# Two layers of a decoder trunk on eight cores: value tiles ahead of key panels in the first block, and four reorders

## The chip, the cores and the metric

The kernel runs as one program on the 8 cores of a Trainium2 chip. The metric is the device time of the slowest core in microseconds, the median of several runs. Engines go by the names of the profile: PE (TensorE), DVE (VectorE), ACT (ScalarE), POOL (GpSimd) and SP (SyncE, which issues most loads). Cores 0 to 3 lie on one die, 4 to 7 on the other.

## What is computed

One layer with three sub-layers on a residual stream of 2048 tokens by 1024 channels in fp32: a mixer (causal pooling beside a four-head mLSTM with a matrix memory), cross-attention into 256 memory tokens, and a SwiGLU feed-forward layer.

```python
h = rmsnorm(x, g_mix_pre)
proj = h @ w_in                                  # pool | q | k | v | o | gates
pool_out = pool_mixer(proj[..., :OFF_Q], w_pool, pool_scale)
qk = silu(causal_depthwise_conv(proj[..., OFF_Q:OFF_V], conv_qk))
gates = proj[..., OFF_GATE:] + b_gate            # 4 input gates, 4 forget gates
hm = mlstm_heads(q, k, v, gates[..., :H], gates[..., H:])   # log_sigmoid of the forget gates inside
m_out = headwise_rms(hm) * mlstm_norm_g * sigmoid(o)
x = x + rmsnorm(concatenate([pool_out, m_out]) @ w_out, g_mix_post)
x = x + rmsnorm(cross_attention(rmsnorm(x, g_xattn_pre), rmsnorm(mem, g_mem), wq, wk, wv, wo), g_xattn_post)
x = x + rmsnorm((silu(h @ w_gate) * (h @ w_up)) @ w_down, g_ffn_post)       # h = rmsnorm(x, g_ffn_pre)
```

## The kernel before

**Split over cores.** Each core owns 256 tokens (`OWN`) and computes them to the end. The memory of the mLSTM runs over all tokens ahead of them, so each core goes through a window of 2048 tokens that ends with its own, in four blocks of 512 (`BLOCKS`, `BLK`), and for each block it makes the values and gates (`values`, 4 tiles of 128 tokens) and the keys (`keys`, one panel of 512 tokens for each of 4 heads). Core 2's program is the same as core 7's; only its data differ.

**Products in three parts.** Every fp32 operand is split into a rounded part (hi, made by ACT) and the remainder (lo, made by DVE). A product is three matmuls: hi by hi, and twice hi by lo (`three`, L414 to 418; `value_step`, L420 to 429, where each of the three is one matmul of 264 columns and one of 256, since the value and gate columns lie in two banks).

**Loads.** All weights and the window go through one ring of four buffers (`raw`) in the order of the list `STREAM`. SP issues load n when load n-4 has been split (`split_done`) and, for x, squared. ACT and DVE walk the same list with `advance(to)`; the number is a place in `STREAM`. The first two loads, w_v0 and x0, come in halves (`first_units`: semaphores `first_hi`, `first_lo`). In the first block a load of values (w_v), one of x and one of keys (w_k) each hold two of the eight k-steps of the contraction. x0 to x3 are the block's four loads of x. A w_k load takes a quarter of the rows for all heads, so that its runs in memory are 1 KB long.

**The start.** `first_panels` (L443 to 460) goes through the four triples as they come: value tiles 0 and 1 for two k-steps, then key panels 0, 1 and 2 for the same two. Then come the spread of the row scales, value tiles 2 and 3, and key panel 3. PSUM has eight banks: value tiles use two each (`v_bank`), key panels one each (`k_bank`), and the sums of squares and their spread take `M0` and `M1` (6 and 7). The sums of squares of block 0 are matmuls against ones (`sum_squares`); ACT makes a first estimate (`guess`), DVE a Newton step (`newton`), and PE spreads the scales over a row (`spread_rs`). ACT takes the values out of PSUM (`keep_values`, which needs the row scales), DVE the keys (`key_panel`: scaling, then four taps of the convolution, `convolve`; ACT applies silu in `silu_panel`).

**Gates.** `log_gates` on DVE and `soft_gates` on ACT take the logarithm of the gates of a block, PE turns them into rows (`turn_gates`), DVE scans them (`weigh`), ACT makes the weights (`decay_weights`), PE turns them back into columns (`turn_columns`).

**Later places that the change touches.** After the last block, keys and queries of the own tokens are finished on DVE. Then `spread_neg` puts a row statistic into banks `M0` and `M1`; DVE reads it for the four heads' arguments (`probs`, L1508 to 1513) and ACT makes four exponentials of it (`q_in`, L1081 to 1085, `q_fade`). PE's memory keys (`memory_keys`, L666) overwrite these banks and so wait for `q_fade`; two matmul groups later `outputs` waits for DVE's `weights`. At the feed-forward layer's start the normalised rows are turned (`turn_rows`), rounded by ACT (`split_rows`, `h_hi`), DVE makes the remainders (`low_rows`, `h_lo`), and the first gate panel waits for these in two halves (L872). The row scales of that layer are spread (`spread_rx(1)`) in the middle of the second panel.

The order of work on each engine is what the program writes out; there is no scheduler. A wait holds up all that is behind it on its engine. In the program:

## Time and profile before

| | |
|---|---|
| median of 3 runs | 607.59 us (605.9 to 608.51) |
| profiled execution, its own time | 606.65 us |
| its span on the slowest core (core 2) | 604.8 us |
| spans of the eight cores | 600.3 to 604.8 us |
| mean granted clock of PE | 0.997 to 0.999 |
| PE busy on core 2 | 586.3 us (97%), 3924 matmuls |
| DVE, ACT busy | 422.6 us (70%), 297.4 us (49%) |
| DMA | 81.71 MB, mean 135 GB/s |

A timeline row gives the start, the duration, engine, line, operation, output and inputs, and in brackets how long the engine stood idle before it and what released it. Matmuls overlap: the step from one to the next is the difference of their starts, and their durations are longer.

### The profile page before, as it was taken

What the parts mean: (1) busy time and instruction counts of PE and PEld (TensorE: products, weight loads), DVE (VectorE), ACT (ScalarE), POOL (GpSimd) and SP (SyncE); (2) the same over time, 40 slices, a digit from 0 to 9 for tenths busy, and PEclk for the clock granted to TensorE, in tenths of its full rate; (3) what the DMA queues carried; (4) which work ended last, traced back from release to release, by engine and by line L of the source; (5) the groups of instructions that cost most, each with busy time, mean ns of one, the idle gap of its engine ahead of it and who ended that gap; (6) DMA issues with size and microseconds to landing.
All of it is one profiled execution on the core that took longest, in us unless ns stands there. A gap on an engine that the chain in (4) does not pass through costs nothing.

```text
span 604.8 us, 9882 instructions; the slowest of 8 cores (600.3 to 604.8 us)
## 1 busy us (share of the span) xinstructions
PE 586.3 (97%) x3924; PEld 536.6 (89%) x3924; DVE 422.6 (70%) x711; ACT 297.4 (49%) x502; POOL 8.1 (1%) x24
## 2 busy tenths in 40 slices
PE   3999999999999999999999999999999999999995
PEld 3899998899899888979889988878999999999994
DVE  2839967926763599988799786778666556665665
ACT  4729552355253344447465564557444444434343
POOL 1000000000000001000000000000000000000000
PEclk9999999999999999999999999999999999999999
DMA  7732120012012103529646634623666565556411
GB/s 206 229 126 89 55 103 36 2 56 83 1 36 70 36 35 122 173 77 280 235 164 215 215 127 155 190 90 135 212 212 198 184 190 194 175 186 197 175 70 69
DMA packets 24588, 81.71 MB, mean 135 GB/s; under 512 B 2720, under 2 KB 4768, under 8 KB 24544
## 3 DMA queue, kind: packets, MB, share of 16 engines
q1 hardware_dynamic: 23136, 76.59, 38.6%
q0 software_dynamic: 1264, 4.46, 2.3%
q8 instruction: 31, 0.51, 0.3%
q14 instruction: 13, 0.11, 0.1%
q10 hardware_dynamic: 144, 0.05, 0.0%
HBM read 80.04 MB, written 1.05 MB: 134 GB/s over the span
## 4 chain that ended last, share of the span: by engine, by line
PE 90%; DVE 6%; DMA 2%; ACT 1%; issue 1%; SPq 0%; DVEq 0%; ACTq 0%
PE ps L416 23%; PE ps L418 22%; PE ps L417 22%; PE ps L427 8%; PE ps L428 7%; PE ps L502 2%; DMA raw<-in_w_k 2%; DVE conv L1376 1%; PE ps L488 1%; PE ps L525 1%; DVE v_slots L1252 1%; DVE w_slots L1252 1%; PE ps L848 1%; PE ps L513 1%; PE ps L729 1%
## 5 line engine op out<-in xcount | busy, mean ns | idle before, releaser
L1252 DVE TENSOR_TENSOR w_slots<-raw,w_slots 128x1024 fp32r<-128x1024 f32 x58 | 69.5, 1221 | 25.7 <-ACT w_slots L915 25.5
L1252 DVE TENSOR_TENSOR v_slots<-raw,v_slots 128x1024 fp32r<-128x1024 f32 (+1 forms) x59 | 70.7, 1223 | 23.6 <-ACT v_slots L915 23.4
L915 ACT ACTIVATE w_slots<-raw 128x1024 fp32r<-128x1024 f32 x58 | 59.2, 1047 | 6.0 <-DMA raw<-in_wq 3.0
L416 PE MATMUL ps<-turned,w_slots 128*128 128x256 f32 x216 | 61.2, 283 | 0.9 <-DVE turned L1631 0.9
L915 ACT ACTIVATE v_slots<-raw 128x1024 fp32r<-128x1024 f32 (+1 forms) x59 | 60.2, 1051 | 2.6 <-DMA raw<-in_w_v 1.4
L418 PE MATMUL ps<-turned,w_slots 128*128 128x256 f32 x216 | 61.1, 283 | 0.0
L417 PE MATMUL ps<-turned,w_slots 128*128 128x256 f32 x216 | 61.1, 283 | 0.0
L417 PE MATMUL ps<-turned,v_slots 128*128 128x256 f32 x200 | 56.0, 280 | 0.0
L418 PE MATMUL ps<-turned,v_slots 128*128 128x256 f32 x200 | 56.0, 280 | 0.0
L416 PE MATMUL ps<-turned,v_slots 128*128 128x256 f32 x200 | 55.9, 280 | 0.0
L427 PE MATMUL ps<-v_slots,late_slots 128*128 128x264 f32 x192 | 47.0, 287 | 0.0
L428 PE MATMUL ps<-v_slots,late_slots 128*128 128x256 f32 x192 | 46.5, 281 | 0.0
L416 PEld LDWEIGHTS ps<-turned,w_slots 128*128 128x128 f32 x216 | 41.4, 192 | 1.6 <-issue 1.1
L417 PEld LDWEIGHTS ps<-turned,w_slots 128*128 128x128 f32 x216 | 41.4, 192 | 0.4
L418 PEld LDWEIGHTS ps<-turned,w_slots 128*128 128x128 f32 x216 | 41.4, 192 | 0.0
L417 PEld LDWEIGHTS ps<-turned,v_slots 128*128 128x128 f32 x200 | 37.6, 188 | 0.4
L416 PEld LDWEIGHTS ps<-turned,v_slots 128*128 128x128 f32 x200 | 37.6, 188 | 0.4
L418 PEld LDWEIGHTS ps<-turned,v_slots 128*128 128x128 f32 x200 | 37.9, 190 | 0.0
L1376 DVE SCALAR_TENSOR_TENSOR conv<-u,columns,conv 128x512 f32<-128x512 f32 x48 | 36.1, 752 | 1.7
L427 PEld LDWEIGHTS ps<-v_slots,late_slots 128*128 128x128 f32 x192 | 36.2, 188 | 0.3 <-issue 0.3
L428 PEld LDWEIGHTS ps<-v_slots,late_slots 128*128 128x128 f32 x192 | 36.2, 188 | 0.0
L416 PE MATMUL ps<-late_slots,w_slots 128*128 128x512 f32 (+1 forms) x96 | 35.4, 369 | 0.0
(326 smaller groups left out, 1535.4 us busy)
## 6 DMA issues: line engine op xcount, KB each, us to landing
raw<-in_w_gate SPq DMA_DIRECT2D x22, 512.0 KB, 3.2
raw<-in_w_up SPq DMA_DIRECT2D x22, 512.0 KB, 4.5
raw<-in_w_down SPq DMA_DIRECT2D x22, 512.0 KB, 4.0
raw<-in_x SPq DMA_DIRECT2D x15, 512.0 KB, 3.9
raw<-in_wk SPq DMA_DIRECT2D x8, 512.0 KB, 3.6
raw<-in_w_out SPq DMA_DIRECT2D x8, 512.0 KB, 5.5
raw<-in_wq SPq DMA_DIRECT2D x8, 512.0 KB, 4.2
raw<-in_wv SPq DMA_DIRECT2D x8, 512.0 KB, 4.2
```

What stands on the lines that cost most here:

```text
L416: nc.tensor.matmul(out, w[0], x[0], start=start, stop=False)
L417: nc.tensor.matmul(out, w[0], x[1], start=False, stop=False)
L418: return nc.tensor.matmul(out, w[1], x[0], start=False, stop=stop)
L427: nc.tensor.matmul(ps[:, bank, 0:VA], x[xl], w[wl][:, 0:VA], start=begin, stop=end)
L428: ins = nc.tensor.matmul(ps[:, bank + 1, 0:VW - VA], x[xl], w[wl][:, VA:VW], start=begin, stop=end)
L488: ins = nc.tensor.transpose(ps[:, bank, h * P:(h + 1) * P], k_t[:, h, i * P:(i + 1) * P], ident[:])
L502: ins = nc.tensor.matmul(out, kn[:, i % 2, h], vn[:, v_slot(n), h], start=i == 0 and h % 2 == 0, stop=i == tiles - 1 and h % 2 == 1)
L513: ins = nc.tensor.matmul(ps[:, ss_bank(n), i:i + 1], square_space[:, 0, i * P:(i + 1) * P], ones[:], start=True, stop=True)
L525: ins = nc.tensor.matmul(ps[:, M1, i * P:(i + 1) * P], col.to_broadcast([P, P]), ident[:], start=True, stop=True)
L915: ins = nc.scalar.activation(hi, data, ACT.Copy)
L1252: ins = nc.vector.tensor_tensor(lo, data, hi.bitcast(F32), ALU.subtract)
L1376: ins = nc.vector.scalar_tensor_tensor(to, tap(c), taps[:, panel, c:c + 1], to, ALU.mult, ALU.add)
```

## The change

1. **First block.** The loads come in the order w_v0, x0, w_v1, x1, w_v2, x2, w_v3, x3, and then the four w_k, each of which is one head's whole panel now (as the weights of later panels are). `first_values` makes all four value tiles at once, in eight banks, and starts with the products of rounded parts, for which it waits on ACT alone. Then the four key panels follow one by one; the first waits for tile 0's eviction. The sums of squares go into the last four columns of bank 1, behind value tile 0, and the spread of the row scales into the middle of key panel 0.
2. **Gates' log of block 0** moves on DVE ahead of the first key panel, on ACT behind the four kept tiles, and `turn_gates(0)` on PE ahead of value tile 1 of block 1. The squares' sum of block 1 is asked for two k-steps later and waits for the third key panel's eviction.
3. **Last block.** The first tap of key panels 2 and 3 is ACT's (`first_key_tap`), as it already was for the queries, and DVE splits a weight load in the meantime.
4. **Memory keys.** ACT makes the exponentials of `q_in` earlier; DVE's four arguments wait for them, and PE waits for DVE's arguments instead.
5. **Feed-forward start.** The first gate panel makes all products with rounded rows first (`gate_high_first`, waits for `h_hi`), and those with remainders then (`h_lo`). The spread of the row scales comes after the second panel.

The numbers of `advance` on ACT and DVE follow the new order of the loads.

```diff
 for kk in range(4):
-    STREAM += [("w_v", kk), ("x", kk), ("w_k", kk)]
+    STREAM += [("w_v", kk), ("x", kk)]
+STREAM += [("w_k", j) for j in range(4)]
...
-        v_bank = lambda n: VB + 2 * (n % 2)
-        k_bank = lambda n: M0 if n == 2 else KB + n % 2
-        ss_bank = lambda n: (M1, KB, M0, M0, M0)[n]
+        v_bank = lambda n: (KB, M0, VB, VB + 2)[n] if n < BT else VB + 2 * (n % 2)
+        k_bank = lambda n: KB + n % 2
+        ss_bank = lambda n: (KB + 1, KB, M0, M0, M0)[n]
+        ss_at = lambda n: BANK - BT if n == 0 else 0
...
+            def value_term(i, k, x_low, w_low, end=False):
+
+                bank, begin = v_bank(i), k == 0 and x_low == 0 and w_low == 0
...
+            def first_values():
+
+                for k in range(2):
+                    pe.wait_ge(first_hi, 2 * k + 2)
+                    for i in range(BT):
+                        value_term(i, k, 0, 0)
+                    pe.wait_ge(first_lo, 2 * k + 1)
+                    for i in range(BT):
+                        value_term(i, k, 0, 1)
+                    pe.wait_ge(first_lo, 2 * k + 2)
+                    for i in range(BT):
+                        value_term(i, k, 1, 0)
+                for k in range(2, KT - 2):
+                    ready(AT["x", k // 2])
+                    for i in range(BT):
+                        value_step(0, i, k)
+                ready(AT["x", 3])
+                for i in range(BT):
+                    value_step(0, i, KT - 2)
+                    if i == 0:
                         sum_squares(0)
+                    value_step(0, i, KT - 1).then_inc(v_done, 1)
...
             def keys(b, h):
 
                 n = HEADS * b + h
-                pe.wait_ge(k_out, n - 1)
+                if n < 2:
+
+                    pe.wait_ge(v_out, 1)
+                else:
+                    pe.wait_ge(k_out, n - 1)
+                if b == 0:
+                    ready(AT["w_k", h])
...
+                    if n == 0 and k == KT // 2:
+                        spread_rs(0)
...
-            first_panels()
-            spread_rs(0)
-            values(0, 2)
-            values(0, 3)
-            keys(0, 3)
+            first_values()
+            for h in range(HEADS):
+                keys(0, h)
...
-                    pe.wait_ge(q_fade, 1)
+                    pe.wait_ge(args_ready, HEADS)
...
+            def gate_high_first(s, out):
+
+                for k in range(KT):
+                    if k % 4 == 0:
+                        pe.wait_ge(h_hi, 7 + k // 4)
+                    for low in range(2):
+                        nc.tensor.matmul(out, panel_w(s, k)[low], turned[:, 0, k], start=k == 0 and low == 0, stop=False)
+                for k in range(KT):
+                    if k % 4 == 0:
+                        pe.wait_ge(h_lo, 7 + k // 4)
+                    ins = nc.tensor.matmul(out, panel_w(s, k)[0], turned[:, 1, k], start=False, stop=k == KT - 1)
...
+            def first_key_tap(h):
+
+                n = HEADS * LAST + h
+                act.wait_ge(silu_done, n - 1)
+                act.wait_ge(k_out, n + 1)
+                nc.scalar.activation(conv[:, n % 2], u[:, HALO - CONV + 1:HALO - CONV + 1 + BLK], ACT.Copy,
+                                     scale=taps[:, HEADS + h, 0:1]).then_inc(tap_ready, 1)
...
             first_units()
             square(1)
-            advance(12)
+            advance(10)
             guess(0)
             keep_values(0, 0)
+            advance(11)
+            keep_values(0, 1)
+            advance(12)
+            keep_values(0, 2)
+            keep_values(0, 3)
+            soft_gates(0)
             spread_out(0)
...
-            dve.wait_ge(neg_spread, HEADS)
+            dve.wait_ge(q_fade, 1)
```

How the order of instructions changes, at three places. On PE, the start of the program, where `first_lo` and `lo_ready` come from DVE and `first_hi` from ACT; before:

```order
L427 MATMUL ps<-v_slots,x_slots 128x264 [waits first_lo,consts]
L428 MATMUL ps<-v_slots,x_slots 128x256
...
L427 MATMUL ps<-v_slots,x_slots 128x264 [waits first_lo]
L428 MATMUL ps<-v_slots,x_slots 128x256
...
L416 MATMUL ps<-x_slots,w_slots 128x512 [waits lo_ready]
L417 MATMUL ps<-x_slots,w_slots 128x512
L418 MATMUL ps<-x_slots,w_slots 128x512
...
L427 MATMUL ps<-v_slots,x_slots 128x264 [waits lo_ready]
```

After:

```order
L448 MATMUL ps<-v_slots,x_slots 128x264 [waits first_hi,consts]
L449 MATMUL ps<-v_slots,x_slots 128x256
...
L448 MATMUL ps<-v_slots,x_slots 128x264 [waits first_lo]
L449 MATMUL ps<-v_slots,x_slots 128x256
...
L448 MATMUL ps<-v_slots,x_slots 128x264 [waits first_hi]
L449 MATMUL ps<-v_slots,x_slots 128x256
...
L424 MATMUL ps<-v_slots,x_slots 128x264 [waits lo_ready]
L425 MATMUL ps<-v_slots,x_slots 128x256
```

Before, 24 value matmuls stand ahead of the wait for w_k0; now 48 stand ahead of the wait for x1 (`lo_ready`), and no key matmul among them.

On ACT, around the first estimate of the row scales (`rs_y`), where `vn` are the kept values and `ld0` to `ld3` the landed loads; before:

```order
L915 ACTIVATE w_slots<-raw 128x4x256 [waits ld3]
L112 ACTIVATE rs_y<-ps 128x4 [waits ss_done]
L113 ACTIVATE rs_y<-rs_y 128x4 [waits act_own]
L962 ACTIVATE vn<-ps,rs 128x2x128 [waits rs_ready,v_done]
L962 ACTIVATE vn<-ps,rs 128x2x128
L968 ACTIVATE gates<-ps,rs 128x8
L949 ACTIVATE rs_rows<-ps 128x512 [waits rs_spread]
```

After:

```order
L951 ACTIVATE w_slots<-raw 128x1024 [waits ld1]
L113 ACTIVATE rs_y<-ps 128x4 [waits v_done,ss_done]
L114 ACTIVATE rs_y<-rs_y 128x4 [waits act_own]
L1002 ACTIVATE vn<-ps,rs 128x2x128 [waits rs_ready,v_done]
L1002 ACTIVATE vn<-ps,rs 128x2x128
L1008 ACTIVATE gates<-ps,rs 128x8
L951 ACTIVATE w_slots<-raw 128x1024 [waits ld2]
L1002 ACTIVATE vn<-ps,rs 128x2x128 [waits rs_ready,v_done]
L1002 ACTIVATE vn<-ps,rs 128x2x128
L1008 ACTIVATE gates<-ps,rs 128x8
```

The last two w_k loads are split behind the estimate, between the kept tiles. On PE, the end of the turned rows and the first gate panel; before:

```order
L729 MATMUL ps<-ident,kn 128x128 [waits h_ready]
...
L416 MATMUL ps<-turned,w_slots 128x256 [waits h_lo,lo_ready]
...
L416 MATMUL ps<-turned,w_slots 128x256 [waits h_lo]
...
L720 MATMUL ps<-ident,row_stat 128x128 [waits rx_ready]
L720 MATMUL ps<-ident,row_stat 128x128
```

After:

```order
L752 MATMUL ps<-ident,kn 128x128 [waits h_ready]
...
L893 MATMUL ps<-turned,w_slots 128x256 [waits h_hi,lo_ready]
...
L893 MATMUL ps<-turned,w_slots 128x256 [waits h_hi]
...
L897 MATMUL ps<-turned,w_slots 128x256 [waits h_lo]
...
L897 MATMUL ps<-turned,w_slots 128x256 [waits h_lo]
...
L743 MATMUL ps<-ident,row_stat 128x128 [waits rx_ready]
```

Sixteen matmuls with rounded rows stand ahead of the first wait for a remainder, and the spread (`row_stat`) stands 12 matmuls later.

## Rows read from the trace of the kernel before

**Rows 1.** Spans and granted clock of the two slowest cores.

```profile
core 2: 604.8 us, clock 0.998
...
core 7: 604.2 us, clock 0.997
```

**Rows 2.** Waits of PE on core 2: total us, times, longest.

```profile
PE ps L427 <- DVE x_slots L1284: 7.9, 2, 6.9
PE ps L416 <- DVE w_slots L1252: 1.9, 1, 1.9
PE ps L416 <- DVE turned L1631: 0.9, 1, 0.9
PE ps L416 <- ACT spare L1083: 0.6, 1, 0.6
PE ps L720 <- DVE row_stat L130: 0.4, 1, 0.4
PE ps L416 <- DVE u L1452: 0.2, 1, 0.2
```

**Rows 3.** Timeline of PE on core 2 in block 0, and block 1's first product.

```profile
6.94 0.56 PE L427 MATMUL ps<-v_slots,x_slots 128*128 128x264 f32 x1 [6.94 <-DVE x_slots L1284]
...
7.51 0.42 PE L427 MATMUL ps<-v_slots,x_slots 128*128 128x264 f32 x1
...
7.94 0.42 PE L427 MATMUL ps<-v_slots,x_slots 128*128 128x264 f32 x1
...
19.20 0.40 PE L418 MATMUL ps<-x_slots,w_slots 128*128 128x512 f32 x1
...
21.51 0.28 PE L427 MATMUL ps<-v_slots,x_slots 128*128 128x264 f32 x1
...
21.75 0.28 PE L427 MATMUL ps<-v_slots,x_slots 128*128 128x264 f32 x1
...
61.30 0.36 PE L427 MATMUL ps<-v_slots,late_slots 128*128 128x264 f32 x1
```

**Rows 4.** Timeline of PE on core 6: first product, block 1's first product.

```profile
9.18 0.56 PE L427 MATMUL ps<-v_slots,x_slots 128*128 128x264 f32 x1 [9.18 <-DVE x_slots L1284]
...
58.35 0.36 PE L427 MATMUL ps<-v_slots,late_slots 128*128 128x264 f32 x1
```

**Rows 5.** Timeline of core 7: PE's same two, and ACT's fourth load.

```profile
8.66 0.56 PE L427 MATMUL ps<-v_slots,x_slots 128*128 128x264 f32 x1 [8.66 <-DVE x_slots L1284]
...
59.55 0.36 PE L427 MATMUL ps<-v_slots,late_slots 128*128 128x264 f32 x1
...
13.44 1.08 ACT L915 ACTIVATE v_slots<-raw 128x1040 fp32r<-128x1040 f32 x1
```

**Rows 6.** Timeline of ACT, and of DVE at x1, on core 2 at the start.

```profile
5.28 0.72 ACT L936 ACTIVATE x_slots<-raw,columns 128x512 fp32r<-128x512 f32 x1 [0.20 <-DMA raw<-in_x]
...
14.57 1.07 ACT L915 ACTIVATE v_slots<-raw 128x1040 fp32r<-128x1040 f32 x1 [0.22 <-DMA raw<-in_w_v]
15.84 1.34 ACT L913 ACTIVATE x_slots<-raw,columns 128x512 fp32r<-128x512 f32 x2 [0.21 <-DMA raw<-in_x]
...
22.72 1.34 ACT L913 ACTIVATE spare_slots<-raw,columns 128x512 fp32r<-128x512 f32 x2 [2.42 <-DMA raw<-in_x]
...
17.21 1.41 DVE L1248 SCALAR_TENSOR_TENSOR x_slots<-raw,columns,x_slots 128x512 fp32r<-128x512 f32 x2 [0.30 <-ACT x_slots L913]
```

**Rows 7.** Timeline of ACT on core 2: estimate, and tile 0's gates.

```profile
39.35 0.17 ACT L112 ACTIVATE rs_y<-ps 128x4 f32<-128x4 f32 x1 [7.25 <-PE ps L513]
...
41.57 0.27 ACT L968 ACTIVATE gates<-ps,rs 128x8 f32<-128x8 f32 x1
```

**Rows 8.** Timeline of core 2: DVE and PE at the outputs, ACT at the feed-forward start.

```profile
271.61 1.23 DVE L1516 SCALAR_TENSOR_TENSOR spare<-spare 128x1024 f32<-128x1024 f32 x1
...
274.75 0.49 PE L694 MATMUL ps<-vn,late 128*128 128x129 f32 x2
...
409.65 1.17 ACT L1150 ACTIVATE turned<-ps 128x512 fp32r<-128x512 f32 x2 [0.46 <-PE ps L729]
```

More of the change, by code:

```diff
@@ L296, in parts @@
             data = raw[:, n % RAW, 0:width(n)]
-            if name == "w_k":
-                at = slice(2 * j * P, 2 * (j + 1) * P)
-                return data.rearrange("p (h n) -> p h n", h=HEADS), [w_slots[:, :, low, at] for low in range(2)]
             return data, [slot(slot_of(n), low)[:, 0:width(n)] for low in range(2)]
@@ L441, in panel_w @@
                 return [slot(s, low)[:, k * P:(k + 1) * P] for low in range(2)]
-            def first_panels():
-                for kk in range(4):
-                    for k in (2 * kk, 2 * kk + 1):
-                        pe.wait_ge(first_lo, 2) if k == 0 else ready(AT["x", kk])
-                        for i in range(2):
-                            ins = value_step(0, i, k)
-                            if k == KT - 1:
-                                ins.then_inc(v_done, 1)
-                    ready(AT["w_k", kk])
-                    if kk == 3:
-                        sum_squares(0)
-                    for k in (2 * kk, 2 * kk + 1):
-                        for h in range(3):
-                            ins = three(ps[:, k_bank(h)], panel_w(K_SLOT + h, k),
-                                        [xcols(0, k, low, 0, BLK) for low in range(2)], k == 0, k == KT - 1)
-                            if k == KT - 1:
-                                ins.then_inc(k_done, 1)
+            def value_term(i, k, x_low, w_low, end=False):
+                bank, begin = v_bank(i), k == 0 and x_low == 0 and w_low == 0
+                x = xcols(0, k, x_low, i * P, (i + 1) * P)
+                w = slot(V_SLOT + k // 2, w_low)[:, (k % 2) * VW:(k % 2 + 1) * VW]
+                nc.tensor.matmul(ps[:, bank, 0:VA], x, w[:, 0:VA], start=begin, stop=end)
+                return nc.tensor.matmul(ps[:, bank + 1, 0:VW - VA], x, w[:, VA:VW], start=begin, stop=end)
@@ L522, in spread_rs @@
                     pe.wait_ge(arg_ready, n)
+                else:
+                    pe.wait_ge(v_out, 2)
                 for i in range(BT if n < BLOCKS else 2):
@@ L535, in turn_gates @@
                     pe.wait_ge(state_ready, b)
-                else:
-                    pe.wait_ge(k_out, 3)
                 for i in range(BT):
@@ L870, in _ @@
                     ready(POST_AT + p)
-                    for k in range(KT):
-                        if p == FF_U and k % 4 == 0:
-                            pe.wait_ge(h_lo, 7 + k // 4)
-                        if p == FF_U + 1 and k == 4:
-                            spread_rx(1)
+                    if p == FF_U:
+                        ins = gate_high_first(post_slot(p), ps[:, 2, 0:OWN])
+                    for k in range(KT if p > FF_U else 0):
                         ins = three(ps[:, 2 + 2 * (j % 2) + e, 0:OWN], panel_w(post_slot(p), k),
@@ L1068, in _ @@
             post(9)
+            act.wait_ge(neg_spread, HEADS)
+            act.wait_ge(cols_out, BLOCKS)
+            for h in range(HEADS):
+                ins = nc.scalar.activation(q_in[:, h], ps[:, M0 + h // 2, (h % 2) * OWN:(h % 2 + 1) * OWN], ACT.Exp,
+                                           bias=cols[:, 36 + h:37 + h])
+            ins.then_inc(q_fade, 1)
             for g in range(4):
@@ L1373, in convolve @@
                 tap = lambda c: u[:, HALO - CONV + 1 + c:HALO - CONV + 1 + c + size]
-                own.after(nc.vector.tensor_scalar(to, tap(0), taps[:, panel, 0:1], None, ALU.mult))
+                if n < HEADS * LAST + 2:
+                    own.after(nc.vector.tensor_scalar(to, tap(0), taps[:, panel, 0:1], None, ALU.mult))
+                else:
+                    dve.wait_ge(tap_ready, n - HEADS * LAST - 1)
                 for c in range(1, CONV):
```

93 lines of the change are left out of this document (47 added, 46 removed).

## The prediction

> **What bounds the kernel now.** I read the spans of the cores first [rows 1]: the slowest, core 2, takes 604.8 us, core 7 604.2. The profiled execution itself took 606.65, so 1.85 us lie around the span; the median of the three runs is 607.59, 0.94 above it. Next the waits of the tensor engine on core 2 [rows 2]. It is busy for 586.3 us and idle for 18.5: 7.9 us ahead of and in the first value products, 1.9 ahead of the first key products, 0.9 and 0.4 at the start of the feed-forward layer, 0.6 ahead of the memory keys, three waits of 0.2 in the last block (the row for `u`, and one each on `k_t` and `kn`), and some 6.2 after its last product. So what comes between is bound by the tensor engine, and a microsecond saved early reaches the end.
>
> Then its timeline [rows 3]. The start-to-start of a 264 plus a 256 column product is 0.43 us at first (7.51 to 7.94: the 1.2 GHz level) and 0.24 later (21.51 to 21.75: 2.4 GHz). The faster level comes at 19.20, after 2.8 us of gaps and 9.4 us of products at the lower one, which cost 4.7. Block 1 begins at 61.30, so block 0 is **46.8 us** of work at the faster level: 61.30 - 6.94 - 2.8 - 4.7. On a core without a gap the same sum gives the time at the lower level: core 6, 2 x (58.35 - 9.18 - 46.8) = **4.7 us** [rows 4]. I take that where a core starts and is not starved. Core 7 starts at 8.66 and begins block 1 at 59.55 [rows 5], 1.2 us after core 6 which started later: it has a gap too. From block 1 to the end core 2 needs 543.5, core 7 544.65. So the cores differ by their first 20 us, and the slowest are the starved ones.
>
> **First products.** They wait for two results of DVE now, and for ACT's rounded halves after. On core 2 ACT begins the half of x at 5.28 and is through by 5.95 [rows 6]; the first product stands at 6.94. With the same small delay it comes at 6.1: **0.84 us** earlier on each core, for nothing else stands ahead of it. The rest of the first products is covered: eight at the lower level take 1.7 us, and DVE's remainders come within that.
>
> **First block, starvation.** A pair of loads (w_v, x) now feeds four value tiles, 48 products: 24 pairs, 5.8 us at the faster level and 10.4 at the lower, instead of 24 value products and then 18 key products that need a third load. With 4.7 us at the lower level the first loads are worked off 7.85 us after the start: 4.7/0.43 = 10.9 product pairs, and 13.1 more at 0.24. On core 2 that is 13.95. The second pair needs unit x1 split. x1 is now the fourth load and not the fifth. The third and fourth loads have the same sizes within 8 KB, and I let them land as now. In the fourth place ACT began at 14.57 [rows 6]. Where x1 stands now, ACT began at 15.84 and DVE's second half ended at 17.21 + 1.41 = 18.6, 2.8 later; so x1 is ready at 17.3 and the engine waits 3.35 us. On core 7, start 7.82, first loads worked off at 15.65, fourth load begun at 13.44 [rows 5], x1 ready at 16.2: 0.55 us. On core 6, which has no gap now, I take none. The later pairs of loads bring 5.8 us of work each; now ACT begins x1 at 15.84 and x2 at 22.72, three loads in 6.9 us, so two take 4.6: no further gap. All four key panels come after, with 5.5 us each from a load that has landed.
>
> So block 1 begins on core 2 at 6.1 + 3.35 + 2.35 + 46.8 = 58.6 (**2.7** earlier); on core 7 at 7.82 + 0.55 + 2.35 + 46.8 = 57.5 (2.0 earlier); on core 6 at 8.34 + 2.35 + 46.8 = 57.5 (0.84). Bounds for core 2's gap: 0, if the whole-row loads land sooner than the w_k loads, cut in 1 KB runs, do now; 5 us if ACT's extra 1.3 us on a split x delays its ring.
>
> What the tensor engine did before the clock rose is plain; what it loses in a gap is not. The 0.94 us wait at 411 leaves the level as it was; no row here has a gap of 3.35 after the level rose. The Trainium skill, "TensorE: Matmul & The Clock Gate", section "HAM oscillation — how this bites in real kernels", says that an engine starved by loads between tiles is throttled again and runs cold afterwards. By it the second loads would start cold again and core 2 be the later. I go by the row of 0.94, the nearest there is, and take nothing; half of 4.7 us, 2.35, is kept as a rival's price.
>
> **Hand-over to the keys.** The keys take the banks of tile 0 and so wait for its eviction, a new wait at the head of the engine's queue. The chain from ACT's first estimate at 39.35 to the end of the gate copy at 41.57 + 0.27 takes 2.5 us [rows 7]. It starts when tile 0 ends, three tiles' last steps (36 products, 4.3 us) before the keys. It is covered by 1.8 us. Behind it stand a w_k split and tile 1's eviction, 2.1 us, against the spread in the middle of the first panel, 2.7 us into the keys. If a late load eats that cover, its lateness is paid once. Gates' log: it moves ahead of the first panel on DVE, some 1.2 us of small steps which wait for four evictions; they end about 4.6 us into the keys, and the panel comes 6.5 in. The squares of block 1 now also wait for the third panel's reading; DVE reaches it about 25.4 us into the keys and the tensor engine asks at 27.4: cost nothing, cover 2 us. The scan and the columns keep some 4 us.
>
> **Last block.** The three 0.2 us waits sit behind DVE. Two 0.5 us first taps leave it for ACT, and a split moves under the first: up to **0.5** gained, 0 if ACT's reply is as late as its own step. I take 0.5, for ACT has gaps of 2 and 3 us there.
>
> **Memory keys.** They no longer wait for ACT's four exponentials (0.57). But 2.9 us on, the outputs wait for DVE's weights: they start at 274.75, while DVE's chain begins at 271.61 when its two splits end anyway [rows 8]. The wait moves there; **0.1** is left, at most 0.57.
>
> **Feed-forward start.** The 0.94 us wait is for ACT's rounding and then DVE's remainder. With rounded products first it lasts until ACT's first half, 409.65 + 0.6 [rows 8]: at 410.4 instead of 411.12, **0.7**. The 0.41 wait for the row scale goes, since the spread stands 12 products later: **0.4**. The down products then come at 422.5 and their operand at about 422.1. Cover 0.4; lower bound 0.7 in all.
>
> **Sum.** 0.5 + 0.1 + 1.1 = 1.7 us behind block 0. Core 2: 604.8 - 2.7 - 1.7 = 600.4. Core 7: 604.2 - 2.0 - 1.7 = 600.5. Core 6: 57.5 + 544.65 - 1.7 = 600.45 at most. The slowest is 600.5, with the 1.85 around it **602.3 us**: 4.3 below the profiled 606.65, 5.3 below the median. The three cores now stand level, so the luck of one load matters less, and I keep 602.3.
>
> **Rivals.**
> (a) The clock falls in the gap. Core 2 then pays 2.35 us more: 604.6. For it: the gap of 3.35 us is the longest after the start. Against: the 0.94 one cost nothing, and on seven cores there is none or a short one. The skill page named above is this rule. Chance 0.2.
> (b) The slowest core of a run starts late rather than starved, like core 6: then only 0.84 and 1.7 are gained, 2.5 of 607.59: 605.1. For it: the late half of x sets both kernels; the timed runs differ by 2.6 us. Against: here the two slowest are the starved ones. Chance 0.17.
> (c) The change does not do what it says: the key wait moves in full, the taps gain nothing, x1 lands as late as it does now, in the fifth place. Then core 2 gets 0.84 plus 0.7, and loses part of the clock's gain: 606. Chance 0.05.
> (d) The other side: with gaps at each pair, the level never rises during the values. 96 pairs at 0.43 take 41.3 us in place of 28.7 (23.0, the 2.35 and the 3.35): 12.6 us more, 615. It is slower than now once the lower level lasts 16.6 us beyond my 4.7 (half of it is 8.3, to 610.6). Against: at the lower level a pair is 10.4 us of work, longer than its loads take, so the gaps close, and the level rose on all cores after such a stretch. Chance 0.03.
> (e) More than I say: the whole-row loads close core 2's and 7's gaps, and start and delay are lucky: 600.5. Within the forecast's range.
>
> **Numbers.** Forecast with (e) 0.55, (a) 0.2, (b) 0.17, (c) 0.05, (d) 0.03. A measurement of this kernel tells about 0.5%, 3 us, from no change: faster is below 604.55 and slower above 610.6. The forecast counts as faster; (a) lies on the bound of 604.55, and 0.17 of its 0.2 is put there too, since the level may also fall late in the gap and cost less: 0.72. The rest of (a), (b) and (c) are the same: 0.25, of which 0.01 goes to slower, for what I have not seen: 0.24. With (d) that is 0.04. The range runs from 600.4 (e) to 605.8, over (b) and its bounds.
>
> **What would show it.** First product near 6 to 8.4 us, without DVE as its releaser; one gap before the 49th product on the starved cores, none on the others; clock up within 5 us of the start; block 1 at 57 to 58.6 on all; no wait at the first key product; the wait on `spare` gone and one of about 0.5 on the weights in its place; the wait on `turned` 0.2 to 0.3, none on `row_stat`. It would be wrong if a gap shows between later pairs, if the keys wait for the eviction, or if block 1 holds a wait that it did not have.

## The result: 0.9931 of the time before

The changed kernel takes 602.21 us in the median of seven runs (600.7 to 603.11); the kernel before, on the same chip, 606.96 (604.33 to 608.51). The ratio, estimated from all of these runs, is **0.9931**, 95% interval 0.9911 to 0.9950; the two medians alone give 0.9922. Forecast were 602.3 us. The sum came out, though two of its terms did not: block 0 and the late parts gave more than I said, and on the slowest core of the profiled run a new wait took the rest back.

The profiled run took 603.11 us. First the spans and granted clocks of the cores, in the view of the cores, beside [rows 1]:

```profile
core 2: 596.2 us, clock 0.998
core 3: 601.3 us, clock 0.994
core 4: 600.4 us, clock 0.998
```

Core 2, the slowest before, is now the fastest. The slowest is core 3, with a clock of 0.994 where all others have 0.997 or 0.998. Its waits of the tensor engine (total us, times, longest), beside [rows 2]:

```profile
PE ps L448 <- ACT x_slots L972: 6.3, 1, 6.3
PE ps L413 <- DVE v_slots L1297: 1.9, 1, 1.9
PE ps L424 <- DVE x_slots L1297: 0.8, 1, 0.8
PE ps L717 <- DVE late L1572: 0.5, 1, 0.5
PE ps L893 <- ACT turned L1199: 0.2, 1, 0.2
```

The first row is the new start, released by ACT. The third is the gap ahead of x's second unit. The wait on `spare` is gone and 0.5 us stand at the outputs (L717) in its place; the feed-forward wait is 0.2 instead of 0.9 and 0.4. The second row is new: `v_slots` holds a unit of `w_out`, one of its eight loads of 512 KB. The timeline of the tensor engine on core 2, from the first product to block 1, beside [rows 3]:

```profile
6.09 0.56 PE L448 MATMUL ps<-v_slots,x_slots 128*128 128x264 f32 x1 [6.09 <-ACT x_slots L972]
...
9.27 0.42 PE L448 MATMUL ps<-v_slots,x_slots 128*128 128x264 f32 x1
9.49 0.37 PE L449 MATMUL ps<-v_slots,x_slots 128*128 128x256 f32 x1
9.69 0.28 PE L448 MATMUL ps<-v_slots,x_slots 128*128 128x264 f32 x1
...
13.40 0.28 PE L449 MATMUL ps<-v_slots,x_slots 128*128 128x256 f32 x1
13.66 0.39 PE L424 MATMUL ps<-v_slots,x_slots 128*128 128x264 f32 x1
...
54.72 0.28 PE L424 MATMUL ps<-v_slots,late_slots 128*128 128x264 f32 x1
```

The pace goes from 0.42 us a pair to 0.24 at 9.69, 3.6 us after the start. No gap stands before the second unit's first product (13.66). So 54.72 = 6.09 + 3.6/2 + 46.8: the work of block 0 is what I said. On core 5, which starts first of all (5.35), the same place has the largest gap of the eight:

```profile
15.25 0.39 PE L424 MATMUL ps<-v_slots,x_slots 128*128 128x264 f32 x1 [1.36 <-DVE x_slots L1297]
```

The gap that I had summed for core 2 rested on its fourth load, which ACT began at 14.57 [rows 6]. Now the fourth load is x1, and ACT begins it there at

```profile
10.82 0.73 ACT L949 ACTIVATE x_slots<-raw,columns 128x512 fp32r<-128x512 f32 x1
```

In the mean of the eight cores ACT began the fourth load at 12.2 us before (10.9 to 14.6) and begins it at 11.8 now (10.8 to 13.5): the mean stayed, the row of core 2 did not.

The hand-over to the keys costs nothing. ACT on core 0, estimate and tile 0's gates, beside [rows 7] (11 us earlier than there):

```profile
27.97 0.17 ACT L113 ACTIVATE rs_y<-ps 128x4 f32<-128x4 f32 x1 [4.20 <-PE ps L425]
...
30.19 0.27 ACT L1008 ACTIVATE gates<-ps,rs 128x8 f32<-128x8 f32 x1
```

That is 2.5 us again, and no wait stands at the first key product of any core.

Now the place that took time back, on core 3:

```profile
286.80 0.65 PE L413 MATMUL ps<-v_slots,turned 128*128 128x512 f32 x1 [1.93 <-DVE v_slots L1297]
287.25 0.63 PE L414 MATMUL ps<-v_slots,turned 128*128 128x512 f32 x1
287.67 0.63 PE L415 MATMUL ps<-v_slots,turned 128*128 128x512 f32 x1
...
290.55 0.40 PE L413 MATMUL ps<-v_slots,turned 128*128 128x512 f32 x1
290.79 0.39 PE L414 MATMUL ps<-v_slots,turned 128*128 128x512 f32 x1
```

After the gap of 1.93 us a product takes 0.43 us start to start (0.24 at 290.55): the 1.2 GHz level, for 3.5 us. The table by stretch says the same. Its columns are the stretch, its length, the busy time of PE, PEld, DVE, ACT and POOL, the granted clock, the DMA share and GB/s:

```profile
284.00:286.00 2.00, 0.87 (x4) 0.38 (x2) 1.97 (x4) 0.73 (x1) 0.00 (x0) 1.00 0.82 295
286.00:288.00 2.00, 1.20 (x3) 1.01 (x4) 2.00 (x3) 0.42 (x1) 0.00 (x0) 0.75 0.20 43
288.00:290.00 2.00, 2.00 (x6) 1.51 (x6) 2.00 (x3) 0.00 (x0) 0.00 (x0) 0.50 0.85 277
```

The wait and the level (half of 3.5) together cost core 3 about 3.7 us. Core 4 waited 1.67 at the same place and kept its level. The releaser is DVE, but the chain of waits of core 3 (start, length, what) shows who was late:

```profile
265.70 11.14 DMA raw<-in_w_out
276.84 0.02 issue
276.87 1.15 ACT v_slots L949
```

The second unit of w_out took 11.14 us to land, and ACT, which splits the units in turn, stood 5.6 us for it; what ACT and DVE do next, down to the unit of 286 us, follows behind it in the chain. This is one run: in the seven timed runs the slowest core has a clock of 0.994 three times, as core 3 has here, and in the four others no core is below 0.996. So the wait with a fall of the clock is not in every run.

All kernels tried, each by its profiled run (us; e8, e11 and e12 by the first product that counts): means over the eight cores, with the ratio of the timed runs. "Behind" is from block 1's first product to the core's end; "w_out waits" are those of the tensor engine on units of `w_out`, one number for each core that has over 0.4.

| kernel | first product | block 1 (range) | behind | slowest span | w_out waits | ratio, 95% |
|---|---|---|---|---|---|---|
| before | 8.49 | 58.25 (56.67-61.30) | 543.99 | 604.8 | none | |
| changed | 6.56 | 56.06 (54.72-57.44) | 542.62 | 601.3 | 1.9, 1.7 | 0.9931 (0.9911-0.9950) |
| e1 late only | 7.56 | 57.23 (56.63-58.08) | 542.60 | 601.4 | 0.6, 0.5 | 0.9971 (0.9951-0.9991) |
| e2 first only | 7.39 | 56.42 (54.97-57.41) | 543.76 | 601.1 | none | 0.9963 (0.9950-0.9976) |
| e3 rows of w_k | 8.69 | 57.72 (56.97-58.35) | 544.26 | 603.0 | 0.8 | 0.9983 (0.9972-0.9995) |
| e4 mixed order | 7.22 | 60.36 (58.61-62.91) | 542.19 | 604.5 | 0.7, 0.5 | 1.0027 (1.0012-1.0042) |
| e5 low first | 8.37 | 57.11 (56.23-57.53) | 542.16 | 600.6 | 0.7+0.5 | 0.9949 (0.9924-0.9975) |
| e6 x_own later | 7.20 | 56.18 (55.29-57.55) | 542.26 | 601.9 | 1.9, 0.5 | 0.9937 (0.9912-0.9962) |
| e7 pool later | 7.09 | 56.21 (55.52-57.28) | 543.85 | 602.8 | six, to 3.1 in sum | 0.9996 (0.9980-1.0013) |
| e8 warm | 8.21 | 55.66 (55.18-56.17) | 542.00 | 598.8 | none | 0.9919 (0.9891-0.9947) |
| e9 again | 6.88 | 56.13 (55.55-56.99) | 542.62 | 601.7 | 2.0, 1.9 | 0.9938 (0.9912-0.9965) |
| e10 stagger | 6.60 | 56.22 (55.35-56.96) | 542.56 | 600.1 | 1.1, 1.0, 1.0 | 0.9932 (0.9908-0.9956) |
| e11 warm six | 7.59 | 56.60 (55.30-58.54) | 542.26 | 600.4 | none | 0.9922 (0.9902-0.9943) |
| e12 hi second | 8.38 | 55.27 (54.55-56.10) | 542.38 | 599.3 | 0.9, 0.9 | 0.9918 (0.9905-0.9931) |

### The profile page after: what moved, and what is told of

Same layout as the page of the kernel before. It is cut to its first block, busy times and chain, and to the rows that moved or that the text cites. A ratio compares the mean times of both kernels' runs of the same rounds, so it can differ in the third digit from the quotient of the medians.

```text
span 601.3 us, 9891 instructions; the slowest of 8 cores (596.2 to 601.3 us)
## 1 busy us (share of the span) xinstructions
PE 585.0 (97%) x3924; PEld 536.0 (89%) x3924; DVE 421.7 (70%) x709; ACT 298.8 (50%) x504; POOL 8.1 (1%) x24
## 4 chain that ended last, share of the span: by engine, by line
PE 89%; DVE 5%; DMA 3%; ACT 2%; issue 1%; SPq 0%; DVEq 0%; ACTq 0%
PE ps L413 22%; PE ps L414 22%; PE ps L415 22%; PE ps L424 7%; PE ps L425 7%; PE ps L522 2%; DMA raw<-in_w_out 2%; DMA raw<-in_x 1%; PE ps L508 1%; DVE conv L1429 1%; PE ps L552 1%; PE ps L538 1%; PE ps L871 1%; PE ps L752 1%; DVE conv L1497 0%
## 5 line engine op out<-in xcount | busy, mean ns | idle before, releaser
L413 PE MATMUL ps<-turned,w_slots 128*128 128x256 f32 x208 | 58.9, 283 | 0.0
L415 PE MATMUL ps<-turned,w_slots 128*128 128x256 f32 x208 | 58.8, 283 | 0.0
L414 PE MATMUL ps<-turned,w_slots 128*128 128x256 f32 x208 | 58.8, 283 | 0.0
L413 PEld LDWEIGHTS ps<-turned,w_slots 128*128 128x128 f32 x208 | 39.8, 192 | 0.4
L414 PEld LDWEIGHTS ps<-turned,w_slots 128*128 128x128 f32 x208 | 39.8, 192 | 0.4
L415 PEld LDWEIGHTS ps<-turned,w_slots 128*128 128x128 f32 x208 | 39.9, 192 | 0.0
```

Source lines behind the costliest of these rows:

```text
L413: nc.tensor.matmul(out, w[0], x[0], start=start, stop=False)
L414: nc.tensor.matmul(out, w[0], x[1], start=False, stop=False)
L415: return nc.tensor.matmul(out, w[1], x[0], start=False, stop=stop)
```

## The experiments

**Each half alone.** E1 is the kernel before with the late parts of the diff (last block, memory keys, feed-forward start); e2 the changed kernel with those undone. The edit of e1 at one of its places, that of e2 the reverse:

```diff
-                    pe.wait_ge(q_fade, 1)
+                    pe.wait_ge(args_ready, HEADS)
```

> The kernel before with the small reorders from the last block on alone (the last block's key taps, the memory keys' wait and q_in's exponentials, the first FFN panel); block 0 as before. Theory (the head of the prediction's sum): 1.7 to 2.1 us less behind block 0, nothing ahead of it, block 1's first product at 57 to 61 us as before: 0.9965 to 0.9972 of the time before. Rival (what is gained late is given back at the wait for w_out's units near 286 us, whatever block 0 does): a wait of 1 us or more there on two or more cores and 0.998 to 1.000. If the collision near 286 us comes from the cores being level after the new first block, this run shows at most 0.7 us of it on any core, as the kernel before does.

> The changed kernel without its late reorders: the new first block and block 0's gates alone. Theory: all that the start gives and nothing behind it: block 1's first product at 54.7 to 57.5 us, the stretch from there to the end as in the kernel before (the 0.57 us wait of the first memory key back), 0.9950 to 0.9970 of the time before (its slowest core was slow at the start in one run of the profile and less in others). Rival (the slowest core of a run is not set by its start): 0.998 or more. If level cores collide in w_out's loads, the wait near 286 us of over 1 us is here on one or more cores too.

Late parts 0.9971, 1.8 us of 605.45; first block 0.9963, 2.2 us. Together 4.0, and the changed kernel gains 3.8 to 4.2 of it (0.9938 in e9, 0.9931 in the result): they add, as far as intervals of 0.8 and 1.2 us to each side can tell. In the profiles too: "behind" falls by 1.4 us in e1 (less than the 1.7 expected) and by 0.2 in e2, block 1 comes 1.8 us earlier in e2. In e1 it came 1.0 earlier as well, with block 0 as before, and 0.9 of that is that the first loads landed sooner (first product 7.56 instead of 8.49). So a microsecond at block 1 between two single profiles is luck of the loads. E2's rival falls. E1's wants a wait of 1 us on two cores, and its profile has 0.6 and 0.5; its interval alone, to 0.9991, would not rule it out.

**Form of the w_k loads.** The kernel before, with rows of 4 KB:

```diff
-                source = t[name][:, :, at].rearrange("h p n -> p h n") if name == "w_k" else t[name][j]
+                source = t[name][j].rearrange("p (h n) -> p h n", h=HEADS) if name == "w_k" else t[name][j]
```

> The kernel before, with each quarter of w_k laid out contiguously (4 KB for each partition instead of four pieces of 1 KB), everything else as it was. It tells the form of the load from the order of the work. Theory (order and first products matter, the form of w_k's load does not): block 1's first product within 0.5 us of the kernel before's on the median core, 0.999 to 1.001. Rival (the short packets of w_k held up x's units, and the change gained by whole rows): the gaps ahead of the second x unit go, block 1 0.5 to 2 us earlier on several cores, 0.996 to 0.998.

0.9983: between the two expectations, and "no change" lies just outside its interval. One gap is left, 0.34 us on core 7, and no core is as late as core 2 was, which one profile alone can't put down to the form. So in the old order the form of the load is worth some 1 us (0.3 to 1.7), where my theory had nothing. How much of the changed kernel's gain it is stays open: no run has the new order with the old form.

**Order of the loads.** The changed kernel with its loads in the old order:

```diff
-    STREAM += [("w_v", kk), ("x", kk)]
-STREAM += [("w_k", j) for j in range(4)]
+    STREAM += [("w_v", kk), ("x", kk), ("w_k", kk)]
```

> The changed kernel with its loads in the old order (a unit of w_v, of x and a whole panel of w_k in turn), the order of the products as changed. Theory (leaving w_k out of the first eight units matters, since the second x unit becomes fourth instead of fifth and the last one eighth instead of eleventh, and 48 products are done in 13 us): gaps ahead of each new x unit grow on all cores, 3 to 6 us in sum, block 1's first product at 58 to 61 us, 1.001 to 1.006 of the time before. Rival (products start early and the clock's rise bounds the start, not the loads): block 1 within 0.7 us of the changed kernel's, 0.993 to 0.995.

1.0027: the theory stands, and 1.0% between this and the changed kernel is the largest effect of the study. (The gaps ahead of x's units are 0.9 to 3.3 us in sum on a core, where I expected 3 to 6; only three cores have over 3.) Four value tiles per pair of loads need that pair alone at the front. It shows the clock as well. Core 1, the tensor engine's timeline and the table by stretch:

```profile
17.61 0.59 PE L423 MATMUL ps<-v_slots,x_slots 128*128 128x264 f32 x1 [2.46 <-DVE x_slots L1296]
18.00 0.41 PE L424 MATMUL ps<-v_slots,x_slots 128*128 128x256 f32 x1
```

```profile
17.00:18.00 1.00, 0.39 (x2) 0.39 (x2) 1.00 (x2) 1.00 (x2) 0.00 (x0) 0.80 0.86 267
18.00:19.00 1.00, 1.00 (x6) 1.00 (x6) 0.97 (x2) 0.01 (x1) 0.00 (x0) 0.50 0.81 221
...
21.00:22.00 1.00, 1.00 (x11) 1.00 (x10) 0.73 (x1) 1.00 (x3) 0.00 (x0) 0.99 0.50 70
```

The level fell after a gap of 2.46 us and was back at 21.0, on core 1 and likewise on four others (gaps of 2.84, 3.21, 2.33 and 1.75); it held on the three with gaps of 1.81, 1.34 and none there. This is rival (a)'s mechanism. The Trainium skill, "TensorE: Matmul & The Clock Gate", section "HAM oscillation — how this bites in real kernels", says that a tensor engine that waits for loads between tiles, some 3 to 5 us in the kernel told of there, is throttled again and starts the next tile cold. On five of eight cores the trace agrees, at the price of half of 3.4 us each, and already after shorter waits, down to 1.75 us; in the changed kernel itself the longest gap at this place, 1.36 us, left the level alone.

A short gap can do it too. On cores 1 and 7 of e4 the level fell (at 34.7 and 33.2 us) with a gap of only 0.87 and 0.88 us ahead, behind which stood the eight products of the squares' sum, of one column each. Core 7:

```profile
31.27 1.05 PE L537 MATMUL ps<-ones,square_space 128*128 128x1 f32 x8 [0.88 <-DVE square_space L1320]
...
33.11 0.31 PE L424 MATMUL ps<-v_slots,spare_slots 128*128 128x256 f32 x1
33.23 0.42 PE L423 MATMUL ps<-v_slots,spare_slots 128*128 128x264 f32 x1
```

With gaps of 0.45 and 0.65 us ahead of the same products, on cores 2 and 6, it held.

**Rounded products first.** Undone:

```diff
-                    pe.wait_ge(first_hi, 2 * k + 2)
+                    pe.wait_ge(first_lo, 2 * k + 2)
```

> The changed kernel whose first products wait for the rounding rest (DVE) as before, instead of for the rounded halves alone (ACT). Theory (the prediction's 0.84 us term): PE's first wait ends on DVE, the first product comes about 0.75 to 0.85 us later on every core after the rounded half, the clock's rise and block 1 as much later: 0.9943 to 0.995 of the time before, where the changed kernel had 0.9931. Rival (the wait for the second x unit on cores that start early eats it, and the slowest core is not an early one by itself): within 0.0005 of the changed kernel's 0.9931.

0.9949, as the theory has it, but its interval holds 0.9931 as well. The changed kernel's own trace has the term without the luck of the loads. Core 2, ACT's half of x and DVE's remainder of it:

```profile
5.25 0.70 ACT L972 ACTIVATE x_slots<-raw,columns 128x512 fp32r<-128x512 f32 x1
5.99 0.75 DVE L1333 SCALAR_TENSOR_TENSOR x_slots<-raw,columns,x_slots 128x512 fp32r<-128x512 f32 x1
```

The first product stands at 6.09, 0.14 us after ACT's end, and DVE ends at 6.74: 0.79 us later. On all eight cores, of this kernel and of the one before, DVE is 0.78 to 0.79 behind ACT: the term of 0.84 is 0.79. Between e5 and the changed kernel block 1 comes 1.0 later, and the gaps ahead of x's second unit, on half of the cores in the changed kernel, are gone: part of an early start is handed back at that unit.

**The wait for w_out.** POOL's two gains (1 MB) and x_own (1 MB) are issued at 265.6 and 273.75 us on core 3, in the middle of w_out's units. E6 delays x_own, e7 both, e10 each by one step:

```diff
+            g.wait_ge(used, MK_A + 3)
             g.dma_start(x_own, t["x_own"].rearrange("i p n -> p i n")).then_inc(ld_own, 16)
```

```diff
-            g.wait_ge(s_done, HEADS)
+            g.wait_ge(n_done, TT)
             for a, name in ((0, "g_mix_post"), (1, "g_xattn_pre")):
```

> The changed kernel with POOL's 1 MB load of x_own held until the third memory-key panel is done (about 281 to 283 us instead of 273), after most of w_out's units have landed; it is read first at 294 to 299 us. Theory (x_own and the gains collide with w_out's units, and cores that are level collide with each other): the wait near 286 us on w_out's unit goes on all cores or stays under 0.3 us, no clock fall there, w_out's units land in 5 to 7 us instead of 8 to 11 on the worst cores: 0.990 to 0.993. Rival 1 (the loads of the other cores alone make w_out late): the wait of over 0.5 us still on one or more cores, 0.993. Rival 2 (x_own then lands after 294 us and DVE waits for it): a wait of 1 to 3 us ahead of DVE's products of x_own and 0.993 to 0.996.

> The changed kernel with both of POOL's loads, the two gains and x_own (2 MB in all), held until the third memory-key panel is done. Theory: w_out's units have the queues to themselves, landing in under 6 us on all cores, no wait near 286 us on any core; but the gains are read at 291.5 us on the earliest core, and a load of theirs took 7 to 13 us, so DVE is late there by 0 to 4 us and some of it reaches PE: 0.992 to 0.996. Rival (w_out's units are late for another reason, as the raw buffers' turn): landing times stay at 8 us or more on some cores and the wait near 286 us stays.

> The changed kernel with POOL's loads moved one step each: the two gains wait for the outputs (273 us instead of 265), x_own for the third memory-key panel (282 instead of 273). Theory (w_out's first units lose to the gains that are issued 4 us ahead of them): the first units land in under 7 us on all cores, no wait over 0.5 us near 286 us on any core, no clock fall; the gains land at 280 to 284 us and x_own at 290 us, ahead of their first readers at 291 and 294 us: 0.990 to 0.992. Rival (the sum of the bytes between 265 and 290 us is what makes w_out late, whatever the order): landing times of 8 us or more on some core and a wait of over 1 us, here or at a later unit: 0.993 to 0.995.

w_out's units on core 4, from the DMA part of 262 to 292 us (KB each, median us from issue to landing): the changed kernel, then e6, then e7, then e10:

```profile
raw<-in_w_out SPq DMA_DIRECT2D x8, 512.0 KB, 10.6
```

```profile
raw<-in_w_out SPq DMA_DIRECT2D x8, 512.0 KB, 8.5
```

```profile
raw<-in_w_out SPq DMA_DIRECT2D x8, 512.0 KB, 5.1
```

```profile
raw<-in_w_out SPq DMA_DIRECT2D x8, 512.0 KB, 6.6
```

With x_own alone away, core 4 still waits 1.9: not x_own. With the gains away too, no core waits on the first units. Waits of over 1 us come and go between runs, so their absence from two profiles says little; the landing times say more. The second unit, which the chain on core 3 led to, is issued 0.1 us from the first gain, and with the gains there it lands in 5.0 to 11.2 us (the 96 cores of twelve profiles), in 10.9 or more on all five cores that wait over 1.5 us. In e7 and e10, without the gains there, it lands in 4.2 to 5.2 us on all 16 cores. So what makes the first units late is **the gains**, issued beside them. But the delay then costs more. In e7 the last two units collide with the gains and x_own and take 9.1 to 13.9 us, DVE stands 3.4 us for one of them on core 5, and the tensor engine waits for them on six cores, up to 3.1 us: all of the change's gain is gone (0.9996). E10 does half: the median unit lands in 5.2 to 6.6 us on every core and the first units' waits are gone, but the last three take up to 12.3 us, and 1.0 to 1.1 us on three cores, in two waits each, came back at them. 0.9932 is the changed kernel's number. So the rival holds for the total: it is the bytes between 265 and 290 us, and moving them moves the wait.

**Once more.** The changed kernel, unedited:

> The changed kernel once more, as it is, beside the next two. Both theories: 0.992 to 0.994 of the time before. The theory of level cores (the new first block makes the cores level, so w_out's loads collide on purpose every time) expects the wait near 286 us of over 1 us on one or more cores again; the rival (it is the luck of which loads meet, made likelier by any earlier arrival there) expects it to come and go: 0 to 2 cores of 8, anywhere from 0.4 to 2 us, and the slowest core then to be another.

Waits of 1.92 and 1.97 us on cores 5 and 7, not on 3 and 4; again the slowest core is one of them. Of the eight kernels that have both the new first values and the late parts, with the gains where they were, four show over 1 us of such waits on a core (changed, e5, e6, e9) and four do not (e4, e8, e11, e12). The kernels before, e1, e2 and e3 show 0.8 at most, and e1 and e3 are more level than the changed one (block 1 within 1.5 us, not 2.7). So my theory of level cores **falls**. Four of eight kernels against none of four (before, e1, e2, e3) is too few to say that both parts together bring the wait more often than either. One thing in the traces would fit: with the late parts SP issues the third unit of w_out 4.8 us after the second instead of 6.3, so that units 3 to 5 share more of their time with the gains, and the third then lands in 6.7 us or more in the mean instead of 5.4 to 5.8. No run isolates it.

The two cores differ in one thing, in the tables of cores 5 and 7:

```profile
289.00:290.00 1.00, 1.00 (x6) 0.79 (x5) 1.00 (x2) 0.00 (x0) 0.00 (x0) 1.00 0.87 307
```

```profile
289.00:290.00 1.00, 1.00 (x4) 0.81 (x3) 1.00 (x2) 0.00 (x0) 0.00 (x0) 0.50 0.82 336
```

After 1.92 us the level held, after 1.97 it fell.

**A warm start.** Does the lower level bound the first 14 us, or x's second unit? Eight (e8) or six (e11) extra products stand ahead of the first:

```diff
             pe.wait_ge(consts, 7)
+            for _ in range(8):
+                nc.tensor.matmul(ps[:, VB + 3, 0:OWN], ident[:], cap[:], start=True, stop=True)
             first_values()
```

> The changed kernel with 8 extra products of the identity ahead of the first real one, on a bank that is overwritten later; they begin at 2.8 us, as soon as POOL has filled the identity. It adds work that nothing reads. Theory (the lower clock level of the first 4.7 us costs half of it, and x's second unit is the next bound): level rises at 7 to 9 us instead of 9.3 to 13.8, but the gaps ahead of the second x unit grow by as much on the cores that start early (2 to 4 us, and the level may fall in them), so block 1 comes 0 to 1.5 us earlier on the late cores and no earlier on the early ones: 0.9915 to 0.9945. Rival (the clock alone bounds the start): block 1 earlier by 2 us on every core and 0.989 to 0.991.

> The changed kernel with 6 extra products ahead of the first instead of 8, so that PE is free at about 6.5 us instead of 8.0. It adds work that nothing reads. Theory (with 8 the extra work itself held back the first real product on all cores, by 0 to 2 us): first real products from 6.5 us on where the first units are there, block 1 at 54.5 to 56 us, 0.990 to 0.992. Rival (x's second unit, which was waited for on 4 of 8 cores with 8 products, is the bound by now): the waits ahead of it grow by what the start gains, block 1 at 55.2 to 56.2 us as with 8, 0.9915 to 0.9925.

In e8 the level is up at 8.1 to 9.4 us instead of 9.3 to 13.8, and four cores wait for the second unit (0.26 to 1.13 us); block 1 within 1.0 us on all cores, 0.4 earlier in the mean. That is the theory of e8, though its gaps are shorter than the 2 to 4 us expected; and 0.9919 with an interval of 0.9891 to 0.9947 doesn't tell e8 from the changed kernel. In e11 the first real products stand earlier still, and all eight cores wait for the second unit: 2.06 and 2.92 us on cores 2 and 3, where the level fell and block 1 comes at 57.84 and 58.54, later than in the changed kernel; 0.25 to 1.44 on the others. Part of this is luck of the loads: x's second unit is ready, DVE's remainder with it, at 15.1 us in the mean of the cores of e11 and at 14.4 in e8. The rival of e11 is right on the cause, though block 1 comes later than either side said: **x's second unit is the bound**, at 13.9 to 16.3 us wherever it is waited for in the new order, whatever the start. An engine that gets there sooner only idles longer, and may lose its clock.

**The second unit by its rounded half.** So the next edit is there, over e8:

```diff
+                terms = ((0, 0), (0, 1), (1, 0))
+                for step, (x_low, w_low) in enumerate(terms):
+                    pe.wait_ge(*((hi_ready, AT["x", 1] - 1), split_done(AT["w_v", 1]), split_done(AT["x", 1]))[step])
+                    for k in (2, 3):
+                        for i in range(BT):
+                            value_term(i, k, x_low, w_low)
-                for k in range(2, KT - 2):
+                for k in range(4, KT - 2):
```

> The changed kernel with 8 extra products ahead of the first (as in the warm run) and, new, the products of the second x unit in the order of the rounded halves: all those of rounded x and rounded w_v first, which wait for ACT alone, then the two kinds with a rounding rest. Theory (x's second unit is the bound at 14.1 to 15.9 us in every form tried, and 1.4 us of that is DVE's rests behind ACT): the wait ahead of the second unit ends on ACT, 1.2 to 1.4 us earlier, so waits of under 1.2 us go and block 1 begins at 53.9 to 55.3 us: 0.9895 to 0.9915. Rival (the clock's rise and the later units of x hold it): the gap moves to the third x unit or the last keys, block 1 at 55.2 to 56.2 us as in the warm run, 0.9915 to 0.9925.

One wait is left, on core 2, where e8's core 6 had its largest:

```profile
15.10 0.39 PE L424 MATMUL ps<-v_slots,x_slots 128*128 128x264 f32 x1 [1.13 <-DVE x_slots L1299]
```

```profile
14.45 0.39 PE L448 MATMUL ps<-v_slots,x_slots 128*128 128x264 f32 x1 [0.23 <-ACT x_slots L957]
```

The wait went, as the theory says, but the time is in the rival's range. Block 1 begins at 55.27 in the mean, 0.8 before the changed kernel's and 46.8 or 47.3 us after the first product on every core. What stands ahead of that first product is now the extra products themselves: ACT's half of x is through at 5.4 to 7.6 us, and the first product that counts comes right behind the last extra one, at 7.7 to 9.3. 0.9918 (0.9905 to 0.9931) is the lowest of the study; its interval touches 0.9931, so that it beats the changed kernel is what its profile shows, not what its timed runs prove.

## Why the prediction was right, and where it was not

- **What bounds.** Right: 46.8 us of work in block 0 held on every core within 0.3, and what was saved early reached the end.
- **First products, 0.84.** The mechanism is right (ACT is the releaser). The term is 0.79. In the mean of the eight cores the start came 1.9 us earlier; the other 1.1 is when the first loads landed, and e1, with the old start at 7.56, shows that this much comes by luck. I had taken each core's landing in one profile for a property of the kernel.
- **Starvation.** The place is right, and x1 as fourth load is what matters (e4). The size is not: I let core 2 wait 3.35 us and it did not wait; the longest gap of eight was 1.36. The step that failed is "I let them land as now", taken core by core: the fourth load does land as before in the mean (ACT begins it at 11.8 us, before at 12.2), but I had given core 2 its own old row of 14.57, the latest of eight, and it came at 10.82. Nothing ties that row to the core: in 31 timed runs of the kernel before, taken beside e1, each of the eight cores is the slowest at least once, and core 2 is it three times. Hence block 1 at 54.7 to 57.4 instead of 57 to 58.6.
- **4.7 us at the lower level.** 4.6 in the mean, but 3.0 to 6.2 by core.
- **Clock in a gap (a).** It did not decide ahead of block 1, since the gaps were short; e4 and e11, with gaps of 1.75 to 3.21 us there, show it at work. My row of 0.94 was too short to stand for 3.35: the three longest gaps, of 2.84, 2.92 and 3.21 us, all cost the level. Had core 2 waited as I summed, the 1.7 us that such a fall costs would probably have been due as well. That this step did no harm is luck: the gap did not come.
- **Hand-over, gates.** Right: no wait.
- **Late parts, 1.7.** Core 2 needed 543.5 from block 1 on and now needs 541.5, as cores 0 and 7 do, which have no late wait either: 2.1. The waits are as told at the outputs (0.5), at the feed-forward start (0.2) and on the row scale (none). In the last block two waits of 0.2 stayed of three, so 0.2 is gained where I took 0.5. The waits of core 2 shrink by 1.4 in all; the other 0.7 stands in no wait of over 0.15 us, and where it comes from stays open.
- **What I did not see.** "If block 1 holds a wait that it did not have" looked at the wrong place: it came behind, at w_out's units near 286 us, up to 1.9 us, and 3.7 with the clock. [rows 8] show DVE and the tensor engine there, but I never looked at the DMA queues of that stretch, which POOL and SP share. In the profiled run (603.11 us) it took back all that block 0 and the late parts gave beyond my sum, and 0.8 us more. That the same evens out the median of 602.21, so that it meets 602.3, is an inference: that run has no profile. By its parts the forecast was lucky: core 3 is neither starved nor late at the start.
- **Rival (b)** was in part the truth: the late block 1 of one core (61.30) was not typical: with the old order the latest core of e1 starts it at 58.1 and that of e3 at 58.4.

## What to carry to other kernels

When several cores run one program, a late core of one profile is a draw, not a property: take the gain of a reorder from the median core, and the range from the spread. A load that feeds more work per byte belongs at the front alone; moving it was worth more here than starting earlier (1.0% in e4 against 0.2% in e5). Before a stage is brought forward, look at every queue that issues transfers near it, also those of engines that the change doesn't touch: here the gains' issue and the wait lie 21 us apart.

## What the runs showed of the hardware

- At the faster level, the clock fell after gaps of 1.75, 1.93 (twice), 1.97, 2.06, 2.24, 2.33, 2.46 (twice), 2.84, 2.92 and 3.21 us, at once or up to 1.4 us later, and held through 1.81, 1.92 and 2.40 and through all 15 of 1.24 to 1.69. So the length alone does not decide between 1.75 and 2.4 us. Twice, in e4, it fell after a gap of 0.87 and 0.88 us with eight products of one column behind it. Each time it was back some 3.4 us after it fell: 1.7 us lost.
- At the start, where no gap stood in it, the pace rose 2.7 to 6.2 us after the first product, with the same work.
- The granted-clock column reads 1.00 ahead of that first rise (core 2 of the changed kernel, 6 to 9 us), while a pair of products takes 0.43 us: there the pace tells the level, not the column.
- Two gain loads of 512 KB, broadcast to all partitions, took 11.2 and 13.1 us on core 4 of the changed kernel, issued beside the second of w_out's units, and 4.0 and 5.7 on the same core of e7, issued behind the sixth.
